# A norm factor made with tokens on partitions, and rearranged first and last steps, in a hybrid encoder block

### What is the reference?

```python
def rmsnorm(x, g):
    y = x * rsqrt(mean(x * x, axis=-1) + EPS)
    return y * g

# 1024 tokens, width 1024, MLP width 4096
h = rmsnorm(x, g_mix)
z = h @ w_in
...                      # recurrent branch and windowed attention give y_lru, y_att
x = x + concatenate([y_lru, y_att]) @ w_out
h = rmsnorm(x, g_ffn)
x = x + square(relu(h @ w_ff1)) @ w_ff2
gate = sigmoid(rmsnorm(x, g_ple) @ w_ple_gate)
x = x + gate * (p @ w_ple_proj)
return rmsnorm(x, g_final)
```

### What was edited?

At the start the first tile of `h_hi` is made by DVE instead of ACT, the vectors are loaded by SP's queue and the second tile of `x` by ACT's. For tokens 512 to 1023 of the feed-forward norm, four one-column products replace the 128x512 sum; ACT takes the root of 128x4, DVE its reciprocal and four 128x128 diagonals, TensorE spreads them into bank 6 in the middle of the second half of the first product, and ACT copies the bank to `r_ffn` ahead of `first_square(0)`. At the end the factor is spread into two banks; DVE multiplies seven tiles straight from one, ACT copies the other for POOL, which multiplies one tile instead of two; and the scaled last tiles stay in `xT`.

```diff
--- before.py
+++ after.py
@@ -77,7 +77,7 @@
 GATE_BANKS = (0, 1, 5, 6)
 
 SP_STORES, ACT_STORES = (slice(0, 2), slice(4, 6)), (slice(2, 4), slice(6, 8))
-POOL_OUT, DVE_OUT = (6, 7), range(6)
+POOL_OUT, DVE_OUT = (7,), range(7)
 LAST_HALVES = PARTS[LAST][1] // P
 FIN_BANKS = (4, 5)
 RING_FREE = 2
@@ -237,6 +237,8 @@
         t_made, t_high, t_ready = ({i: sem(f"{n}{i}") for i in (1, 2, 3, 4)} for n in ("t_made", "t_high", "t_ready"))
         u_scaled = sem("u_scaled")
         fin_diagonal, fin_spread, fin_kept = (sem(n) for n in ("fin_diagonal", "fin_spread", "fin_kept"))
+        ffn_inverse, ffn_diagonal, ffn_spread, ffn_kept = (
+            sem(n) for n in ("ffn_inverse", "ffn_diagonal", "ffn_spread", "ffn_kept"))
         relu_done, u_sq, u_ready, y_added, pp_ready, gate_scaled, x_gated, fin_ready = (
             sem(n) for n in ("relu_done", "u_sq", "u_ready", "y_added", "pp_ready", "gate_scaled", "x_gated",
                              "fin_ready"))
@@ -364,10 +366,11 @@
 
         def scaled(k):
 
-            width = PARTS[LAST][1]
-            if k in POOL_OUT:
-                return xT[:, k, tokens(LAST)]
-            return bank[(7, 0, 1)[k // 2]][:, k % 2 * width:(k % 2 + 1) * width]
+            return xT[:, k, tokens(LAST)]
+
+        def ffn_tokens(c):
+
+            return slice(HALF + c * P, HALF + (c + 1) * P)
 
         def fin_column(c):
 
@@ -419,7 +422,7 @@
 
 
             sp.dma_start(stage[:, 0, 0:QP], w_in[0, 0, :, 0:QP]).then_inc(first_w_in, 16)
-            sp.dma_start(xT[:, 1, half(0)], x[P:2 * P, half(0)]).then_inc(x_in[0], 16)
+            sp.dma_start(vec[:, :], vectors).then_inc(vec_in, 16)
             sp.dma_start(stage[:, 0, QP:HP], w_in[0, 0, :, QP:HP]).then_inc(stage_in[0], 16)
             for k in (2, 3):
                 sp.dma_start(xT[:, k, half(0)], x[k * P:(k + 1) * P, half(0)]).then_inc(
@@ -602,6 +605,7 @@
             pool.wait_ge(x_scaled, KD)
             pool.wait_ge(fin_kept, 1)
             for k in POOL_OUT:
+                pool.wait_ge(out_ready[k], LAST)
                 pool.tensor_tensor(result(k, LAST), xT[:, k, tokens(LAST)], r_fin[:, tokens(LAST)], ALU.mult
                                    ).then_inc(out_ready[k], 1)
 
@@ -858,8 +862,20 @@
                     if k == KD - 1:
                         last.then_inc(ff1_done, 1)
                     if hf == 0 and m == 1 and k == 6:
-                        sum_rows(SS_FFN + 1, acc, 7)
+                        pe.wait_ge(rms_done, SS_FFN + 1)
+                        pe.wait_ge(sq_used, SQ_BY[SS_FFN + 1])
+                        for c in range(LT):
+                            column = pe.matmul(bank[7][:, c:c + 1], acc[:, ffn_tokens(c)], ones[:, 0:1], start=True,
+                                               stop=True)
+                        column.then_inc(ss_done, 1)
+                    if hf == 1 and m == 1 and k == 3:
+                        for c in range(LT):
+                            pe.wait_ge(ffn_diagonal, c + 1)
+                            spread = pe.matmul(bank[6][:, c * P:(c + 1) * P], ones[:, :], r_ffn[:, ffn_tokens(c)],
+                                               start=True, stop=True)
+                        spread.then_inc(ffn_spread, 1)
             pe.wait_ge(rms_done, SS_FFN + 2)
+            pe.wait_ge(ffn_kept, 1)
             pe.wait_ge(w_split, 2 * (FF_FIRST + 2))
             ff2(0)
             pe.wait_ge(relu_done, 4 + 4)
@@ -961,10 +977,11 @@
             pe.wait_ge(last_square, 1)
             for c in range(LAST_HALVES):
                 column_sums(c, ring_tile(sq2, SQ_BY[n] - 1), False, True).then_inc(ss_done, 1)
-            for c in range(LAST_HALVES):
-                pe.wait_ge(fin_diagonal, c + 1)
-                pe.matmul(bank[6][:, c * P:(c + 1) * P], ones[:, :], fin_diag(c), start=True, stop=True
-                          ).then_inc(fin_spread, 1)
+            for b in (6, 7):
+                for c in range(LAST_HALVES):
+                    pe.wait_ge(fin_diagonal, c + 1)
+                    pe.matmul(bank[b][:, c * P:(c + 1) * P], ones[:, :], fin_diag(c), start=True, stop=True
+                              ).then_inc(fin_spread, 1)
 
 
         @block.scalar
@@ -1014,13 +1031,12 @@
                                scale=1.0 / width).then_inc(rms_done, 1)
 
             act.dma_start(xT[:, 0, half(0)], x[0:P, half(0)]).then_inc(first_x_in, 16)
-            act.dma_start(vec[:, :], vectors).then_inc(vec_in, 16)
+            act.dma_start(xT[:, 1, half(0)], x[P:2 * P, half(0)]).then_inc(x_in[0], 16)
             act.wait_ge(consts, 3)
             act.activation(lam[:, 2, :], ones[:, 0:LT], ACT.Square)
             act.wait_ge(first_w_in, 16)
             act.activation(w_hi[:, 0, 0:QP], stage[:, 0, 0:QP], ACT.Copy).then_inc(first_high, 1)
             act.wait_ge(vec_in, 16)
-            act.wait_ge(first_x_in, 16)
 
             def mix_high(k, hf):
 
@@ -1034,7 +1050,7 @@
 
                 square(KD * hf + k, sq, xT[:, k, half(hf)])
 
-            mix_high(0, 0)
+            act.wait_ge(h_high, H_MIX + 1)
             mix_high(1, 0)
             act.wait_ge(stage_in[0], 16)
             act.activation(w_hi[:, 0, QP:HP], stage[:, 0, QP:HP], ACT.Copy).then_inc(w_high, 1)
@@ -1226,9 +1242,13 @@
             piece_free(act, 10)
             high(2 * FF_FIRST + 2)
             high(2 * FF_FIRST + 3)
-            root(SS_FFN + 1, 7, r_ffn, D)
+            act.wait_ge(ss_done, SS_FFN + 2)
+            act.activation(lam[:, 3, :], bank[7][:, 0:LT], ACT.Sqrt, bias=eps[:, 0:1], scale=1.0 / D
+                           ).then_inc(rms_done, 1)
             for k in range(KD):
                 ffn_scale(k, 1)
+            act.wait_ge(ffn_spread, 1)
+            act.activation(r_ffn[:, half(1)], bank[6][:, :], ACT.Copy).then_inc(ffn_kept, 1)
 
             def first_square(j):
 
@@ -1390,6 +1410,8 @@
                 act.activation(fin_column(c), bank[FIN_BANKS[c]][:, 0:1], ACT.Sqrt, bias=eps[:, 0:1], scale=1.0 / D
                                ).then_inc(rms_done, 1)
             final_scale(KD - 1)
+            act.wait_ge(fin_spread, 2 * LAST_HALVES)
+            act.activation(r_fin[:, tokens(LAST)], bank[7][:, 0:PARTS[LAST][1]], ACT.Copy).then_inc(fin_kept, 1)
             for run in ACT_STORES:
                 for k in range(run.start, run.stop):
                     act.wait_ge(out_ready[k], LAST + 1)
@@ -1506,10 +1528,12 @@
 
             dve.memset(kT[:, 0:PAD], 0.0).then_inc(pads_ready, 1)
             dve.memset(vT[:, 0:PAD], 0.0).then_inc(pads_ready, 1)
+            dve.wait_ge(vec_in, 16)
+            dve.wait_ge(first_x_in, 16)
+            dve.tensor_scalar(h_hi[:, 0, half(0)], xT[:, 0, half(0)], v_mix[:, 0:1], None, ALU.mult).then_inc(h_high, 1)
             dve.wait_ge(first_high, 1)
             dve.tensor_tensor(w_lo[:, 0, 0:QP], stage[:, 0, 0:QP], w_hi[:, 0, 0:QP], ALU.subtract
                               ).then_inc(first_low, 1)
-            dve.wait_ge(vec_in, 16)
             def mix_low(k, hf):
 
                 split_low(H_MIX + KD * hf + k, xT[:, k, half(hf)], v_mix[:, k:k + 1], k, hf)
@@ -1848,13 +1872,19 @@
 
             first_relu(0)
             first_relu(1)
+            dve.wait_ge(rms_done, SS_FFN + 2)
+            dve.reciprocal(lam[:, 3, :], lam[:, 3, :]).then_inc(ffn_inverse, 1)
+            dve.wait_ge(ffn_inverse, 1)
+            for c in range(LT):
+                dve.tensor_scalar(r_ffn[:, ffn_tokens(c)], ident[:, :], lam[:, 3, c:c + 1], None, ALU.mult
+                                  ).then_inc(ffn_diagonal, 1)
             w_low(2 * FF_FIRST + 2)
-            invert(SS_FFN + 1, r_ffn)
             hidden_low(0)
             hidden_low(1)
             for i in (3, 1):
                 for k in range(LT):
                     t_make(i, k)
+            dve.wait_ge(ffn_kept, 1)
             first_relu(2)
             first_relu(3)
             add_ff(0, 0)
@@ -1974,11 +2004,9 @@
             for k in range(KD - 2, KD):
                 out_tile(k, 1)
             dve.wait_ge(fin_spread, LAST_HALVES)
-            r_last = r_fin[:, tokens(LAST)]
-            dve.tensor_copy(r_last, bank[6][:, 0:PARTS[LAST][1]]).then_inc(fin_kept, 1)
-            dve.wait_ge(fin_kept, 1)
-            dve.wait_ge(x_scaled, KD - 2)
+            r_last = bank[6][:, 0:PARTS[LAST][1]]
             for k in DVE_OUT:
+                dve.wait_ge(x_scaled, k + 1)
                 dve.tensor_tensor(result(k, LAST), scaled(k), r_last, ALU.mult
                                   ).then_inc(out_ready[k], 1)
```

### Where does the old version spend its time?

How to read it: one execution, slowest core, us unless ns; L and a number is a source line. 1 busy time by engine, 2 the same in 40 slices (tenths; PEclk the granted TensorE clock), 3 DMA queues, 4 the chain that set the end, 5 groups by cost and what they waited for, 6 DMA issues and landing times.

```text
span 1072.3 us, 13881 instructions
## 1 busy us (share of the span) xinstructions
PE 1061.2 (99%) x4956; PEld 869.0 (81%) x4956; DVE 679.6 (63%) x931; ACT 467.9 (44%) x806; POOL 417.0 (39%) x283
## 2 busy tenths in 40 slices
PE   8999999999999999999999999999999999999997
PEld 7877787777887888888888888888888888888897
DVE  7988787888799643643544544544534544697648
ACT  7467836555683332332332322322322422666334
POOL 0000061334136626426426425435435445295221
PEclk9999999999999999999999999999999999999998
DMA  9111110111011121120111111112112112420004
GB/s 335 40 40 40 40 69 21 40 41 40 0 40 40 40 79 40 39 78 39 39 72 45 39 55 63 39 40 77 39 39 78 39 39 78 158 78 1 1 2 158
DMA packets 20179, 61.06 MB, mean 57 GB/s; under 512 B 2096, under 2 KB 4144, under 8 KB 20144
## 3 DMA queue, kind: packets, MB, share of 16 engines
q1 hardware_dynamic: 19312, 59.78, 15.5%
q10 hardware_dynamic: 832, 0.83, 0.2%
HBM read 56.40 MB, written 4.19 MB: 57 GB/s over the span
## 4 chain that ended last, share of the span: by engine, by line
PE 90%; DVE 6%; ACT 2%; issue 1%; DMA 0%; POOL 0%; DVEq 0%; ACTq 0%; POOLq 0%
PE bank L613 29%; PE bank L615 29%; PE bank L614 29%; PE bank L728 1%; PE bank L699 1%; ACT raw L1193 1%; DVE xT L1847 1%; DVE t_lo L1796 1%; PE bank L743 0%; PE bank L758 0%; DVE raw L1790 0%; DMA vec<-in_vectors 0%; ACT h_hi L1185 0%; DVE r_mix L1433 0%; DVE r_ffn L1433 0%
## 5 line engine op out<-in xcount | busy, mean ns | idle before, releaser
L613 PE MATMUL bank<-h_hi,w_hi 128*128 128x512 f32 (+1 forms) x722 | 278.3, 385 | 0.1
L614 PE MATMUL bank<-h_lo,w_hi 128*128 128x512 f32 (+1 forms) x722 | 274.5, 380 | 0.0
L615 PE MATMUL bank<-h_hi,w_lo 128*128 128x512 f32 (+1 forms) x722 | 274.5, 380 | 0.0
L1847 DVE TENSOR_TENSOR xT<-bank,xT 128x512 f32<-128x512 f32 x256 | 172.2, 688 | 109.9 <-PE bank L615 109.9
L613 PE MATMUL bank<-u_hi,w_hi 128*128 128x512 f32 x512 | 199.8, 390 | 0.1
L615 PE MATMUL bank<-u_hi,w_lo 128*128 128x512 f32 x512 | 199.2, 389 | 0.0
L614 PE MATMUL bank<-u_lo,w_hi 128*128 128x512 f32 x512 | 199.2, 389 | 0.0
L613 PEld LDWEIGHTS bank<-h_hi,w_hi 128*128 128x128 f32 x722 | 135.7, 188 | 33.6 <-issue 6.2
L615 PEld LDWEIGHTS bank<-h_hi,w_lo 128*128 128x128 f32 x722 | 135.8, 188 | 26.3
L614 PEld LDWEIGHTS bank<-h_lo,w_hi 128*128 128x128 f32 x722 | 135.8, 188 | 25.4 <-issue 0.5
L560 POOL TENSOR_TENSOR w_lo<-w_raw,w_hi 128x1024 fp32r<-128x1024 f32 x30 | 74.0, 2489 | 123.5 <-ACT w_hi L1285 115.7
(11 more groups left out here) (238 smaller groups left out, 1726.1 us busy)
## 6 DMA issues: line engine op xcount, KB each, us to landing
w_raw<-in_w_ff SPq DMA_DIRECT2D x60, 512.0 KB, 3.9
stage<-in_w_in SPq DMA_DIRECT2D x13, 512.0 KB, 6.3
stage<-in_w_out SPq DMA_DIRECT2D x8, 512.0 KB, 4.4
stage<-in_w_ple_gate SPq DMA_DIRECT2D x8, 512.0 KB, 3.4
xT<-in_x SPq DMA_DIRECT2D x6, 512.0 KB, 11.0
stage<-in_w_ff SPq DMA_DIRECT2D x4, 512.0 KB, 3.2
out_x<-xT SPq DMA_DIRECT2D x4, 512.0 KB, 2.9
out_x<-xT SPq DMA_DIRECT2D x6, 256.0 KB, 2.2
```

The costliest lines, as they stand in the source:

```text
L613: pe.matmul(o, whi, hh, start=first, stop=False, skip_group_check=onto)
L614: pe.matmul(o, whi, hl, start=False, stop=False, skip_group_check=onto)
L615: return pe.matmul(o, wlo, hh, start=False, stop=last, skip_group_check=onto)
L1847: dve.tensor_tensor(dst, bank[4 + q % 4][:, :], dst, ALU.add).then_inc(y_added, 1)
```

### How fast was the old version?

| what | value |
|---|---|
| time, median of 3 (lowest to highest) | 1074.22 us (1074.09 to 1074.86) |
| the profiled execution: time, span | 1074.16 us, 1072.3 us |
| PE, DVE, ACT, POOL busy | 99%, 63%, 44%, 39% of the span |
| chain that ended last | PE 90%, DVE 6%, ACT 2%, issue 1% |
| mean granted TensorE clock | 0.997 |
| ACT copy of a 128x512 PSUM bank (L1281) | 598 ns |
| DVE reciprocal of 128x512 (L1433, on `r_ffn`) | 3348 to 3352 ns, from 287.0 and 303.8 us |

### What was predicted before the run?

TensorE was taken to bound the kernel, except where it waits in block 0 of the MLP and at both ends. The sum was 1074.2 + 2.4 + 0.15 - 0.1 = 1076.7 us, range 1075.2 to 1077.7.

### Faster or slower?

Change in run time: +0.15%.

The changed kernel took 1076.46 us (median of 18 runs, 1075.86 to 1077.37) against 1074.31 us (18 runs) for the kernel before: the medians differ by 2.15 us. The ratio over all runs is 1.0015, 95% interval [1.0009, 1.0022], so it is slower, by an amount that lies around 0.2%. The kernel before took either about 1074.2 us or about 1075.7 us from run to run (5 of these 18 runs and 17 of the 32 beside the experiments are of the upper kind, at the same granted clock, cause not shown), and its profiled execution is of the lower kind. The profiled execution of the changed kernel was the quickest of its 18: 1075.86 us, span 1073.9 us against 1072.3 us.

What follows compares the result with a forecast made beforehand.

Steps and rivals of the forecast that it cites:

- The middle: Block 0 of the MLP: ACT's squares wait for the spread and copy, delaying low parts and TensorE's start at 340.95: +2.4 us.
- The added TensorE work inside the delay: Feed-forward norm spread: its 0.95 us of TensorE work adds nothing further, since TensorE would wait anyway.
- The start: Kernel start: vectors land much alike on either queue, but DVE's low parts come 0.3 us later: about +0.15 us.
- The end: Kernel end: the 0.42 us copy goes, but DVE multiplies seven tiles at about 0.35 us instead of six: -0.1 us.
- slower by over 0.2%: Whole kernel: the case that the change makes it slower by more than 0.2%, chance 0.63.
- strongest way to the other side: Block 0 and ends: DVE regains the delay, leaving little over 0.95 us, less 0.5 at start and 0.4 at end: 1074.2 us.

### Why was the prediction right, and where a term was off?

**The main cause.** The changed kernel is slower because ScalarE's first squares of the MLP's block 0 now wait behind the spread of the norm factor and its copy, and a chain of VectorE work follows those squares without slack for some 30 us, up to the product of TensorE that waits for `t_lo`. With only the feed-forward part changed, that product started at 343.39 us instead of 340.95, and the span grew by 2.4 us. TensorE loses the time on the way there: each bank that `ff2(0)` fills again must first be emptied by an addition in that same VectorE stream, and it waited so, 0.3 us each time, seven times instead of three. Two runs isolate the cause. The kernel before with one wait added, which held the first square from 305.84 to 308.24 us and added no work at all, moved the product to 343.31 us and took 1076.82 us. The full change with the copy moved behind the two pairs of squares, the same work in another order, had the product at 341.30 us and took 1074.49 us. Of the 2.36 us that the stretch from the column sums to the product had grown by, it gave back 1.8.

**The middle, forecast +2.4 us: right.** It was +2.36 us in the profiled execution, once its earlier start is reckoned in, and +2.44 us at the product with the middle changed alone. The step was to ask what ended the idle time ahead of VectorE's low parts. It was ScalarE, by 0.22 us, so the 3.35 us reciprocal was hidden behind ScalarE's scalings and its removal by itself could give almost nothing; after the change VectorE has 4.55 us of idle time in its place. That the delay then reaches TensorE whole was right too, though the forecast named only the wait for `t_lo`, and most of it is lost earlier, at the banks. The Trainium skill says under "PSUM — Partial Sum Buffer", section "Engine vs sequencer instructions", that ScalarE's queue is strict FIFO. By that rule the wait for the spread holds every later instruction of the engine, and the trace agrees: the squares, whose inputs were ready when the scalings ended at 305.15 us, started at 307.86.

**The added TensorE work inside the delay: right, but it is not free without the delay.** The spread held TensorE 0.8 us (0.95 was forecast). Between the column sums and the product that waits, TensorE lost 2.36 us with the spread and 2.27 us with the bare wait and no added work; in the second case it waited for a bank ten times instead of seven. With the squares early again 0.54 us of the loss stayed. The kernel then took 1074.49 us, level with before by its interval [0.9988, 1.0006], but that holds the gain of the ends, which alone gave 1073.76 us. The four column sums cost what the one wide sum did: 298.52 to the second product behind them at 299.65 is 1.13 us, where it was 298.89 to 299.98, 1.09 us.

**The start, forecast +0.15 us: wrong in sign in the profiled execution.** The failed step is that the vectors, behind 256 KB on either queue, should land much alike. With the vectors on SyncE's queue they were used from 4.91, 4.34 and 4.45 us on in three kernels; on ScalarE's queue, from 5.65, 5.73 and 5.10 us on in three others. With one and the same start code the first use differs by up to 0.6 us, so one profile of a kernel says little of it. What the earlier use bought by 298 us was 0.37 us in the full change, 0.2 us with the copy moved and nothing with the ends changed alone, and the second part of the first weights came into use at 6.60, 6.89 and 7.11 us in these three. On ScalarE's queue, 5.10 instead of 5.65 us bought nothing by 298 us either. So the earlier landing is worth 0 to 0.4 us. The Trainium skill's "DMA: Bandwidth & Descriptors", section "Issuing engines are not separate DMA queues", has transfers of all issuing engines interleave on the same 16 DMA engines. That the weights come later where the vectors come early would fit that, but no run here shows it, and why the vectors land earlier on SyncE's queue is not settled by these runs.

**The end, forecast -0.1 us: right in sign, too small.** It was -0.43 us of span in the full change and -0.4 us with the ends changed alone. The products on VectorE gave 0.14 us, as forecast. The rest I had not counted: from the end of the last store's issue to the end of the span it was 3.29 us before (1069.01 to 1072.3) and 3.02 us after (1070.88 to 1073.9). Chance alone is unlikely: it is 3.27 to 3.32 us in the three traces with the old end and 2.98 to 3.06 us in the three with the new one. The last store is another one now, on ScalarE's queue instead of SyncE's; whether that is the reason no run shows.

**The total.** 1076.7 us was forecast within 1075.2 to 1077.7, and 1076.46 us measured; two small terms at the ends were off by 0.3 to 0.5 us each, in the direction that makes the kernel quicker. That the medians differ by 2.15 us, so near the 2.45 us of the forecast, is in part luck: in the traces the middle's 2.36 us less what the ends gave is 1.6 us, and the profiled execution lies 0.6 us under the median of its kernel, for reasons that no trace shows. The chance of 0.63 that I gave to slower by over 0.2% was higher than it should have been: the interval of the ratio, 1.0009 to 1.0022, lies mostly below that bound. Of the strongest way to the other side one half, that VectorE's chain regains the delay, did not happen at all: 2.01 us at the second `u_lo` was 1.99 us at the product. The other half, vectors half a microsecond earlier and an end 0.4 us shorter, did.

### What carries over to other kernels?

A long instruction is worth removing only if the idle time after it is not ended by someone else: read what releases the next instruction of that engine, and price the change from there. Where a new wait has to go into an in-order stream, put it behind the instructions that already have their inputs and that a chain hangs on; here two lines moved on ScalarE were worth 1.8 us out of a loss of 2.4. And the wait of the bottleneck engine can read the same (0.5 us) in all versions while the instruction it precedes moves by 2.4 us, the time having gone in gaps of 0.2 us that no row marks. So compare start times, not only waits.

### What did the runs show that I had not expected?

The subtraction of two SBUF tiles of 128x512 on VectorE took 0.61 us each in a row of four (2.49 us), and 0.68 us as a row by itself, while POOL was idle; beside POOL's operations it took 1.18 us, and once 1.72 us. The addition from a PSUM bank took 0.68 us in both cases. I had used the longer figure without seeing how rigid it makes the chain: where VectorE got ahead by 2.5 us it lost 0.5 us of it on that one subtraction. The Trainium skill's "SBUF — State Buffer", section "Who interferes with whom", says that a VectorE instruction with two SBUF inputs contends with a GpSimd instruction that reads SBUF, under an exclusive lock; the three durations agree with it, and no run here takes POOL's work away to show it.
